# Modulation columns of two gated blocks moved into the down slabs of three earlier blocks

## The chip, the cores and the metric

The program runs on one core of one Trainium2 chip. The metric is the device time of one execution in microseconds (us), taken over several runs of which the median counts. All times in this document are in us unless they are marked ns.

The engines go by the names of the profile: PE is the matrix engine, PEld its weight loads, DVE the vector engine, ACT the scalar engine, POOL the general engine, SP the queue that issues the weight transfers. Each engine takes its own instructions in the order in which they are written, and they wait for one another by semaphores.

## The reference

Two network blocks follow one another on 512 tokens of width 1024. The first has two layers, each of them a mixer and a convolutional feed-forward part. The second has two layers with gated feed-forward parts on both sides of a mixer, and scales, shifts and gates all its norms by a modulation vector `m` that hangs on a small input `c` (and, for the 256 context tokens of its first layer, on `c_ctx`):

```python
def second_block(x, c, ctx, c_ctx, w_mod, b_mod, norm_g, ffn_w13, ffn_w2, ...):
    silu_c, silu_cc = jax.nn.silu(c), jax.nn.silu(c_ctx)
    for i in range(2):
        m = (silu_c @ w_mod[i] + b_mod[i]).reshape(b, 1, 9, d)          # d = 1024
        if i == 0:
            mc = (silu_cc @ w_mod[i] + b_mod[i]).reshape(1, 1, 9, d)
            cs = half_ffn(ctx, norm_g[i, 0], mc[:, :, 0], mc[:, :, 1], mc[:, :, 2], ffn_w13[i, 0], ffn_w2[i, 0])
        x = half_ffn(x, norm_g[i, 0], m[:, :, 0], m[:, :, 1], m[:, :, 2], ffn_w13[i, 0], ffn_w2[i, 0])
        ...                                                             # mixer with m[3:6], second half_ffn with m[6:9]

def half_ffn(x, g, shift, scale, gate, w13, w2):
    return x + 0.5 * gate * swiglu(rms_norm(x, g) * (1 + scale) + shift, w13, w2)
```

The modulation vector of both layers has 2 x 9 x 1024 entries. The kernel cuts it into 144 blocks of 128 entries.

## The kernel before

**Slabs.** Every large product runs over weight slabs of 128 x 2048 values, 1 MB each, in one long stream. For a slab, SP loads `raw` (two buffers), ACT rounds it to `whi`, DVE and POOL subtract to get `wlo`, and PE multiplies in three passes (`h_hi*whi`, `h_lo*whi`, `h_hi*wlo`). The split of slab s+2 is made when PE has finished slab s (`slab_done`), so that it has the whole of slab s+1 to be ready. These splits are `split_next`: ACT L1111 and L1113, DVE L1738 and L1743, POOL L2564. SP may load the next slab into a `raw` buffer once its split is done (`wlo_done`, `wlo_pool_done`).

**Blocks.** A feed-forward block (`ffn`) has 34 slabs: 8 and 8 up slabs, 4 down slabs, 6 up slabs, 4 down slabs, and a last round of 4 shorter down slabs. An up slab gives one of 22 column chunks of the hidden layer (`chunk`); a down slab gives 256 columns of the output, which DVE adds to `x` (`residual`, L1876 without a gate and L1878 with one). The two rounds of 4 down slabs are in `round_`, and the work after them (`early`) comes before the last round. The blocks in order are: `conv0`, `conv1` (convolutional), `ctx_ffn` (the context tokens), and the gated `ffn00`, `ffn01`, `ffn10`, `ffn11`.

**Modulation.** A modulation column is one block of 128 entries for one of the two inputs. ACT issues the load of 512 KB into one of two buffers `mraw` (`mod_load`, L1257), DVE multiplies it with the input's row `crow` and sums along the row into `modT` (`mod_column`, L1890: the product goes to an unused accumulator bank, and an accumulator read follows). `mod_load` waits on `mod_col` until the column that used the same buffer is done. There are 188 columns: 44 blocks for both inputs, in `conv0` and `conv1`, two columns a chunk; and 100 blocks for one input, two a chunk, in `ffn00` (44), `ffn01` (44) and the last six chunks of `ffn10` (12). After the second round of a block, `mod_bias` waits for its columns and adds the bias (L1901); `adapt` (L1911, L1915) makes scales and gates of them.

**The end of `conv1`.** There the `early` work on DVE is `before_last_round`: `adapt`, then seven adds (L1767, `add_square`) that sum the squares of the context tokens for their norm `ctx0`; ACT makes the squares (L1127, `ctx_squares`). PE needs that sum in the middle of the last round:

```python
            def last_round(name, T, after=None):
                s = slab_of(name, 30)
                for i in range(4):
                    ...
                    slab_out(s + i, (s + i) % 2, mid_hi[:, 0], mid_lo[:, 0], 6, T,
                             split0=SPLIT[name][0] + 16 if i == 0 else None)
                    if after and i == 0:
                        stat(after, 0)
```

With `after="ctx0"`, `stat` (L524) waits for the last add and multiplies the sums with a matrix of ones; PE's second short slab stands behind it. The other blocks end in `last_halved`, where the first such product comes after the third slab.

Of the kernel before, what the change touches and what calls it, by code (L numbers as in the profile page):

```python
# [166 lines left out]
for _name, _k in [("eps", 1), ("norm_mix", 16), ("norm_ffn", 16), ("conv_w", 2 * 3 * 2 * FC), ("conv_b", 2 * 2 * FC),  # L167
# [24 lines left out]

MOD = {"conv0": (0, 0, 1, 0), "conv1": (0, FC, 1, 2 * FC), "ffn00": (0, 2 * FC, 2, 4 * FC),
       "ffn01": (0, 4 * FC, 2, 6 * FC), "ffn10": (16, 6 * FC, 2, 8 * FC)}
NBLOCK = 2 * N_MOD * DC

def build(nc, w_rank, stream, mod_stream, c_rows, params, xT, ctxT, keep, k_even, k_odd, k_a, w_a2, pool_w, w_spT, b_sp, out):  # L200
# [3 lines left out]
    with ExitStack() as es:  # L204
# [888 lines left out]
        def _(act):  # L1093
# [165 lines left out]
            def ffn(name, kind, T, layer, middle=None, early=None, each=None):  # L1259
                s0, n0 = slab_of(name), SPLIT[name][0]  # L1260
                def chunk(s, slot, c, i2, n, dst):

                    b = n % 2
                    g, v = acc[slot][0][:, 0:T], acc[slot][1][:, 0:T]
                    mods = name in MOD and c >= MOD[name][0]
                    if mods:
                        cm, m0, per, q0 = MOD[name]
                        m, q = m0 + per * (c - cm), q0 + 2 * (c - cm)
                    act.wait_ge(slab_done, s + 1 + i2)  # L1270
                    if kind == "conv":
                        wc = PC["conv_w"] + layer * 3 * 2 * FC
                        bc = PC["conv_b"] + layer * 2 * FC
                        act.wait_ge(stg_ready, n - 1 + i2)
                        A(cg[:, b, 0:T], g, ACT.Identity, scale=par[:, bass.ds(wc + 2 * 2 * FC + c + i2, 1)],
                          bias=par[:, bass.ds(bc + c + i2, 1)]).then_inc(center_done, 1)
                        A(cv[:, b, 0:T], v, ACT.Identity, scale=par[:, bass.ds(wc + 2 * 2 * FC + FC + c + i2, 1)],
                          bias=par[:, bass.ds(bc + FC + c + i2, 1)]).then_inc(center_done, 1)
                    else:
                        act.wait_ge(stg_ready, n - 1 + i2)  # L1280
                        if T == CTX:
# [12 lines left out]
                    if mods and per == 2 and m + 2 < NBLOCK:  # L1294
                        mod_load(m + 2, q + 1, i2, per)

                def silu_table():
                    if T == CTX:
                        A(small[:, 63:64], par[:, PC["eps"]:PC["eps"] + 1], ACT.Silu)

                def up(s, c0, cnt, slot_mid, between=None):
                    assert (n0 + c0) % 2 == 0

                    tail = 2 if name in MOD and MOD[name][1] + MOD[name][2] * (c0 + cnt - MOD[name][0]) == NBLOCK else 0
# [5 lines left out]
                    with act.Fori(0, (cnt - tail) // 2 - 1) as i:  # L1310
# [4 lines left out]
                    for j in range(cnt - tail, cnt):  # L1315
                        chunk(s + j, (s + j) % 2, c0 + j, 0, n0 + c0 + j, mid_hi[:, slot_mid, j, 0:T])

                up(s0, 0, 8, 0, middle)
                up(s0 + 8, 8, 8, 1)
                for i in range(4):  # L1320
                    split_next(s0 + 16 + i)
                    if each:
                        each(i)

                up(s0 + 20, 16, 6, 0)
                for i in range(4):
                    split_next(s0 + 26 + i)
                    if each:
                        each(4 + i)
                if early:  # L1330
                    early()
# [389 lines left out]
        def _(dve):  # L1721
# [158 lines left out]
                    ins.then_inc(x_written, 1)  # L1880
                split_next(s[0] + i)

            def mod_column(name, q, i2=0):

                cm, m0, per, q0 = MOD[name]
                m, w = (m0 + (q - q0) // 2, q % 2) if per == 1 else (m0 + q - q0, 0)
# [3 lines left out]
                V.scalar_tensor_tensor(out=flat[3], in0=mraw[:, m % 2], scalar=1.0, in1=crow[:, w], op0=ALU.mult,  # L1890
                                       op1=ALU.mult, accum_out=modT[:, bass.ds(m + per * i2, 1), w])\
                    .then_inc(mod_col, 1)

            def mod_bias(name):

                cm, m0, per, q0 = MOD[name]
                n = per * (FC - cm)
                dve.wait_ge(mod_col, q0 + 2 * (FC - cm))
                b0 = PC["b_mod"] + m0
                for w in range(2 if per == 1 else 1):  # L1900
                    link(V.tensor_tensor(modT[:, m0:m0 + n, w], modT[:, m0:m0 + n, w], par[:, b0:b0 + n], ALU.add))  # L1901

            adapted = [0]

# [15 lines left out]
            def ffn(name, kind, T, layer, gate, middle=None, early=None, each=None):  # L1920
                s0, n0 = slab_of(name), SPLIT[name][0]
                def chunk(s, slot, c, i2, n):
# [32 lines left out]
                    if name in MOD and c >= MOD[name][0]:  # L1955
                        q = MOD[name][3] + 2 * (c - MOD[name][0])
                        mod_column(name, q, i2)
                        mod_column(name, q + 1, i2)

                def up(s, c0, cnt, between=None):  # L1960
                    for j in range(2):
# [7 lines left out]
                def round_(s, r):  # L1969
                    for i in range(4):  # L1970
                        residual((s, i), (name, r), T, gate)
                        if each:
                            each(4 * r + i)

# [780 lines left out]
def modulation_stream(w_mod):  # L2755

    w = np.asarray(w_mod).reshape(2, D, N_MOD * DC, P).transpose(0, 2, 3, 1)
    return np.ascontiguousarray(w).reshape(NBLOCK, P, D)

def parameter_table(i):
# [91 lines left out]
```

## Time and profile before

| | |
|---|---|
| time of 3 runs | 3283.88, 3285.17, 3287.81; median 3285.17 |
| span of the profiled execution | 3280.4 |
| that execution's own time | not shown apart; the median of the runs is 4.8 above the span |
| PE busy | 3236.6 (99%) |
| DVE, ACT, POOL busy | 1923.8 (59%), 1276.6 (39%), 784.2 (24%) |
| the chain that ended last | PE 96%, DVE 2%, issue 1%, ACT 1% |

The span runs from the first to the last instruction of one profiled execution. The chain that ended last is followed back from the last instruction, at each step to what released it; its shares tell on which engine the time lies. Busy shares are means over stages; what a stage can gain or lose is read from its own rows.

### The profile page before, as it was taken

What the parts mean: (1) busy time and instruction counts of PE and PEld (TensorE: products, weight loads), DVE (VectorE), ACT (ScalarE), POOL (GpSimd) and SP (SyncE); (2) the same over time, 40 slices, a digit from 0 to 9 for tenths busy, and PEclk for the clock granted to TensorE, in tenths of its full rate; (3) what the DMA queues carried; (4) which work ended last, traced back from release to release, by engine and by line L of the source; (5) the groups of instructions that cost most, each with busy time, mean ns of one, the idle gap of its engine ahead of it and who ended that gap; (6) DMA issues with size and microseconds to landing.
All of it is one profiled execution on the core that took longest, in us unless ns stands there. A gap on an engine that the chain in (4) does not pass through costs nothing.

```text
span 3280.4 us, 47114 instructions
## 1 busy us (share of the span) xinstructions
PE 3236.6 (99%) x16830; PEld 2741.2 (84%) x16830; DVE 1923.8 (59%) x2564; ACT 1276.6 (39%) x1957; POOL 784.2 (24%) x491
## 2 busy tenths in 40 slices
PE   8989999999999999999999999999999999999999
PEld 6769888888888888898888878888898888898887
DVE  6467766554577666777645686665562355363333
ACT  5364433364554333643222465322242223442221
POOL 1111222111112222423323131332223231113321
PEclk9999999999999999999999999999999999999999
DMA  4213434331234333555544311453422242322222
GB/s 155 78 33 112 143 130 137 107 105 59 84 109 155 134 128 117 190 182 194 192 146 173 126 40 65 160 199 136 159 103 103 90 173 103 103 91 96 97 100 93
DMA packets 70186, 401.61 MB, mean 122 GB/s; under 512 B 7680, under 2 KB 10384, under 8 KB 31632
## 3 DMA queue, kind: packets, MB, share of 16 engines
q1 hardware_dynamic: 46544, 317.80, 27.4%
q10 hardware_dynamic: 23488, 81.73, 7.2%
q8 instruction: 99, 1.62, 0.2%
q14 instruction: 55, 0.45, 0.0%
HBM read 397.41 MB, written 2.10 MB: 122 GB/s over the span
## 4 chain that ended last, share of the span: by engine, by line
PE 96%; DVE 2%; issue 1%; ACT 1%; DMA 0%; DVEq 0%; SPq 0%; ACTq 0%
PE banks L590 23%; PE banks L591 23%; PE banks L592 23%; PE banks L499 3%; PE banks L500 3%; PE banks L501 3%; PE banks L588 2%; PE banks L631 1%; PE banks L633 1%; PE banks L632 1%; PE banks L587 1%; PE banks L914 1%; PE banks L580 1%; PE banks L581 1%; PE banks L582 1%
## 5 line engine op out<-in xcount | busy, mean ns | idle before, releaser
L2564 POOL TENSOR_TENSOR wlo<-raw,whi 128x512 fp32r<-128x512 f32 (+1 forms) x281 | 439.9, 1565 | 2134.4 <-ACT whi L1111 2134.4
L590 PE MATMUL banks<-h_hi,whi 128*128 128x512 f32 x2400 | 940.5, 392 | 2.1 <-DVE h_lo L2534 0.9
L592 PE MATMUL banks<-h_hi,wlo 128*128 128x512 f32 x2400 | 934.1, 389 | 0.0
L591 PE MATMUL banks<-h_lo,whi 128*128 128x512 f32 x2400 | 934.0, 389 | 0.0
L590 PEld LDWEIGHTS banks<-h_hi,whi 128*128 128x128 f32 x2400 | 450.5, 188 | 102.2 <-issue 7.4
L591 PEld LDWEIGHTS banks<-h_lo,whi 128*128 128x128 f32 x2400 | 450.5, 188 | 94.2 <-issue 2.2
L592 PEld LDWEIGHTS banks<-h_hi,wlo 128*128 128x128 f32 x2400 | 450.5, 188 | 93.9
L1111 ACT ACTIVATE whi<-raw 128x1024 fp32r<-128x1024 f32 (+1 forms) x281 | 294.8, 1049 | 600.6 <-PE banks L592 517.7
L1743 DVE TENSOR_TENSOR wlo<-raw,whi 128x1024 fp32r<-128x1024 f32 (+1 forms) x281 | 442.3, 1574 | 36.5 <-ACT whi L1113 36.4
L590 PE MATMUL banks<-mid_hi,whi 128*128 128x512 f32 x960 | 373.7, 389 | 0.0
L592 PE MATMUL banks<-mid_hi,wlo 128*128 128x512 f32 x960 | 373.5, 389 | 0.0
L591 PE MATMUL banks<-mid_lo,whi 128*128 128x512 f32 x960 | 373.4, 389 | 0.0
L1890 DVE SCALAR_TENSOR_TENSOR banks<-mraw,crow 128x1024 f32<-128x1024 f32 x188 | 318.6, 1695 | 15.5 <-DVE banks L1890 12.7
L1738 DVE TENSOR_TENSOR wlo<-raw,whi 128x512 fp32r<-128x512 f32 (+1 forms) x277 | 254.6, 919 | 103.7 <-ACT whi L1111 96.4
L1952 DVE TENSOR_TENSOR stg<-sg,banks 128x512 f32<-128x512 f32 x88 | 60.5, 688 | 423.2 <-ACT sg L1285 423.2
L1285 ACT ACTIVATE sg<-banks 128x512 f32<-128x512 f32 x88 | 52.7, 599 | 634.3 <-PE banks L592 618.6
L2611 POOL TENSOR_TENSOR mid_lo<-stg,mid_hi 128x512 f32 x132 | 257.4, 1950 | 162.6 <-ACT mid_hi L1293 162.6
L1113 ACT ACTIVATE whi<-raw 128x1024 fp32r<-128x1024 f32 (+1 forms) x281 | 280.8, 999 | 0.0
L1878 DVE SCALAR_TENSOR_TENSOR x<-banks,gates,x 128x512 f32<-128x512 f32 x92 | 64.9, 746 | 259.3 <-PE banks L592 246.9
L592 PEld LDWEIGHTS banks<-mid_hi,wlo 128*128 128x128 f32 x960 | 180.2, 188 | 37.6
L590 PEld LDWEIGHTS banks<-mid_hi,whi 128*128 128x128 f32 x960 | 180.2, 188 | 37.5
L591 PEld LDWEIGHTS banks<-mid_lo,whi 128*128 128x128 f32 x960 | 180.2, 188 | 37.2
(350 smaller groups left out, 4663.1 us busy)
## 6 DMA issues: line engine op xcount, KB each, us to landing
raw<-stream SPq DMA_DIRECT2D x297, 1024.0 KB, 4.8
mraw<-mod_stream ACTq DMA_DIRECT2D x144, 512.0 KB, 3.5
x<-xT SPq DMA_DIRECT2D x8, 256.0 KB, 6.9
out<-x SPq DMA_DIRECT2D x8, 256.0 KB, 2.1
ka<-k_a ACTq DMA_DIRECT2D x1, 1600.0 KB, 7.2
ko<-k_odd ACTq DMA_DIRECT2D x1, 1152.0 KB, 5.5
raw<-stream SPq DMA_DIRECT2D x2, 512.0 KB, 5.9
crow<-c_rows ACTq DMA_DIRECT2D x1, 1024.0 KB, 4.9
```

Source lines behind the costliest of these rows:

```text
L499: mm(o, hi, r_hi, start=first, stop=False)
L500: mm(o, hi, r_lo, start=False, stop=False)
L590: mm(o, hi, a_hi[:, kc, 0:T], start=(kc == 0), stop=False)
L591: mm(o, hi, a_lo[:, kc, 0:T], start=False, stop=False)
L592: last = mm(o, lo, a_hi[:, kc, 0:T], start=False, stop=(kc == K - 1))
L1111: A(whi[:, s % 2, 0:mid], raw[:, s % 2, 0:mid], ACT.Copy).then_inc(whi_half, 1)
L1113: A(whi[:, s % 2, mid:end], raw[:, s % 2, mid:end], ACT.Copy).then_inc(whi_done, 1)
L1738: V.tensor_tensor(wlo[:, s % 2, w], raw[:, s % 2, w], whi[:, s % 2, w].bitcast(F32), ALU.subtract)
L1743: V.tensor_tensor(wlo[:, s % 2, w], raw[:, s % 2, w], whi[:, s % 2, w].bitcast(F32), ALU.subtract).then_inc(wlo_done, 1)
L1890: V.scalar_tensor_tensor(out=flat[3], in0=mraw[:, m % 2], scalar=1.0, in1=crow[:, w], op0=ALU.mult, op1=ALU.mult, accum_out=modT[:, bass.d ...
L2564: G.tensor_tensor(wlo[:, slot, 0:wd], raw[:, slot, 0:wd], whi[:, slot, 0:wd].bitcast(F32), ALU.subtract)\
L2611: G.tensor_tensor(dst, stg[:, (n0 + c0 + j) % 2, 0:T].unsqueeze(1), mid_hi[:, slot_mid, bass.ds(2 * i + j, 1), 0:T].bitcast(F32), ALU.subt ...
```

## The change

The 56 blocks that `ffn01` and `ffn10` had are computed earlier. Each of the eight down slabs of the two rounds of `conv0` and of `conv1` takes two of them, and each of the eight of `ffn00` takes three (2 x 16 + 24 = 56). `ffn01` and `ffn10` have no columns any more. The number of columns stays 188, and so does the number of loads, 144. The blocks lie in the stream in the order in which they are now used (`MOD_ORDER`). In a down slab DVE does its columns behind the residual adds and the split, and ACT issues the loads behind its split. `mod_bias` has one more add in each of its three blocks, and is gone from the two others. On ACT an unrolled pair of chunks at the end of `ffn10` goes back into the loop.

```diff
-MOD = {"conv0": (0, 0, 1, 0), "conv1": (0, FC, 1, 2 * FC), "ffn00": (0, 2 * FC, 2, 4 * FC),
-       "ffn01": (0, 4 * FC, 2, 6 * FC), "ffn10": (16, 6 * FC, 2, 8 * FC)}
+MOD = {"conv0": (0, 1, 2 * FC, 2), "conv1": (FC, 1, 2 * FC + 16, 2), "ffn00": (2 * FC + 32, 2, 4 * FC + 32, 3)}
...
 ACT, in ffn:
+                def down_mods(i):
+                    if name in MOD:
+                        m, q = MOD_AT[name, "down", i]
+                        for j in range(MOD[name][3]):
+                            if m + j + 1 < NBLOCK:
+                                mod_load(m + j + 1, q + j, 0, 0)
...
                 for i in range(4):
                     split_next(s0 + 26 + i)
+                    down_mods(4 + i)
                     if each:
                         each(4 + i)
...
 DVE:
             def mod_bias(name):
-                dve.wait_ge(mod_col, q0 + 2 * (FC - cm))
+                up_at, per, down_at, each = MOD[name]
+                dve.wait_ge(mod_col, MOD_END[name])
+                for m0, n, ws in ((up_at, per * FC, 2 if per == 1 else 1), (down_at, 8 * each, 1)):
...
                 def round_(s, r):
                     for i in range(4):
                         residual((s, i), (name, r), T, gate)
+                        if name in MOD:
+                            m, q = MOD_AT[name, "down", 4 * r + i]
+                            for j in range(MOD[name][3]):
+                                mod_column(m + j, q + j, 0)
                         if each:
                             each(4 * r + i)
```

On DVE, at the end of `conv1`, the rows from the last down slab of the second round to the first of the last round stood like this:

```order
L1876 TENSOR_TENSOR x<-banks,x 128x512 x2
L1738 TENSOR_TENSOR wlo<-raw,whi 128x512
L1743 TENSOR_TENSOR wlo<-raw,whi 128x512
L1901 TENSOR_TENSOR modT<-modT,par 128x22 x2
L1911 SCALAR_TENSOR_TENSOR modA<-modT,par 128x8 x4
L1915 TENSOR_SCALAR gates<-modT 128x8 x2
L1767 TENSOR_TENSOR ss<-ss,sq 128x256 x7
L1876 TENSOR_TENSOR x<-banks,x 128x512 x2
```

and stand like this now (`residual` is L1894, the split L1756 and L1761, the column L1907, the bias L1918, the seven adds L1785):

```order
L1894 TENSOR_TENSOR x<-banks,x 128x512 x2
L1756 TENSOR_TENSOR wlo<-raw,whi 128x512
L1761 TENSOR_TENSOR wlo<-raw,whi 128x512
L1907 SCALAR_TENSOR_TENSOR banks,modT<-mraw,crow 128x1024 x2
L1918 TENSOR_TENSOR modT<-modT,par 128x22 x2
L1918 TENSOR_TENSOR modT<-modT,par 128x16
L1928 SCALAR_TENSOR_TENSOR modA<-modT,par 128x8 x4
L1932 TENSOR_SCALAR gates<-modT 128x8 x2
L1785 TENSOR_TENSOR ss<-ss,sq 128x256 x7
L1894 TENSOR_TENSOR x<-banks,x 128x512 x2
```

Two columns and one bias add stand ahead of the seven adds.

On ACT, at the same place, the rows now are these (the split is L1124 and L1126, the load L1270, the squares of the context L1140); before, the rows L1270 were not there:

```order
L1124 ACTIVATE whi<-raw 128x1024
L1126 ACTIVATE whi<-raw 128x512
L1270 DMA mraw<-mod_stream 128x1024 x2
L1140 ACTIVATE ss<-cx 128x256
L1140 ACTIVATE sq<-cx 128x256 x7
L1150 ACT_TABLE_LOAD
```

Two loads, of which the second waits for a column of the same slab, now stand ahead of the squares.

On DVE, at the end of `ffn00`, the rows from the last down slab of the second round to the first split of the last round now are:

```order
L1896 SCALAR_TENSOR_TENSOR x<-banks,gates,x 128x512 x2
L1756 TENSOR_TENSOR wlo<-raw,whi 128x512
L1761 TENSOR_TENSOR wlo<-raw,whi 128x512
L1907 SCALAR_TENSOR_TENSOR banks,modT<-mraw,crow 128x1024 x3
L1918 TENSOR_TENSOR modT<-modT,par 128x44
L1918 TENSOR_TENSOR modT<-modT,par 128x24
L1928 SCALAR_TENSOR_TENSOR modA<-modT,par 128x8
L1932 TENSOR_SCALAR gates<-modT 128x8 x2
L1896 SCALAR_TENSOR_TENSOR x<-banks,gates,x 128x512 x2
```

Three columns and a bias add stand there that were not in this place before.

## Rows read from the trace of the kernel before

**Rows 1.** Page: busy time, share and instructions of each engine.

```profile
PE 3236.6 (99%) x16830; PEld 2741.2 (84%) x16830; DVE 1923.8 (59%) x2564; ACT 1276.6 (39%) x1957; POOL 784.2 (24%) x491
```

**Rows 2.** Windows, ffn01 and ffn10: length; PE, PEld, DVE, ACT, POOL busy (x); clock; DMA.

```profile
2040.00:2400.00 360.00, 360.00 (x1739) 304.56 (x1738) 213.06 (x245) 102.34 (x141) 103.41 (x55) 1.00 0.45 159
2400.00:2760.00 360.00, 360.00 (x1739) 304.56 (x1739) 159.87 (x187) 104.39 (x146) 102.40 (x56) 1.00 0.32 114
```

**Rows 3.** Timeline of PE, end of conv1: start, length, what, number.

```profile
1275.14 0.39 PE L591 MATMUL banks<-mid_lo,whi 128*128 128x512 f32 x1
1275.36 0.39 PE L592 MATMUL banks<-mid_hi,wlo 128*128 128x512 f32 x1
1275.81 0.70 PE L524 MATMUL banks<-ss,kp 128*128 128x256 f32 x2
```

**Rows 4.** Timeline of DVE at the same place; in brackets idle before, and releaser.

```profile
1267.63 1.29 DVE L1876 TENSOR_TENSOR x<-banks,x 128x512 f32<-128x512 f32 x2 [7.05 <-PE banks L592]
...
1269.43 1.78 DVE L1743 TENSOR_TENSOR wlo<-raw,whi 128x512 fp32r<-128x512 f32 x1
1271.14 0.39 DVE L1901 TENSOR_TENSOR modT<-modT,par 128x22 f32<-128x22 f32 x2
...
1272.15 3.61 DVE L1767 TENSOR_TENSOR ss<-ss,sq 128x256 f32<-128x256 f32 x7
1275.79 1.29 DVE L1876 TENSOR_TENSOR x<-banks,x 128x512 f32<-128x512 f32 x2
```

**Rows 5.** Timeline of DVE: the two columns of a chunk of conv0.

```profile
303.38 1.22 DVE L1890 SCALAR_TENSOR_TENSOR banks<-mraw,crow 128x1024 f32<-128x1024 f32 x1
...
304.77 2.07 DVE L1890 SCALAR_TENSOR_TENSOR banks<-mraw,crow 128x1024 f32<-128x1024 f32 x1
```

**Rows 6.** Timeline of POOL, beside that chunk and at the end of conv1.

```profile
304.33 1.42 POOL L2611 TENSOR_TENSOR mid_lo<-stg,mid_hi 128x512 f32 x1 [3.22 <-ACT mid_hi L1293]
...
1268.83 1.84 POOL L2564 TENSOR_TENSOR wlo<-raw,whi 128x512 fp32r<-128x512 f32 x1 [8.80 <-ACT whi L1111]
```

**Rows 7.** The tile mraw: columns (min, median, max in ns), loads to landing.

```profile
L1890 DVE SCALAR_TENSOR_TENSOR banks<-mraw,crow x188: 1222/1593/2323, 303.4 to 2702.7; 128x1024 f32<-128x1024 f32 x188
...
DMA to landing us min/median/max: 3.2/3.5/5.2
```

**Rows 8.** Timeline of ACT, end of conv1.

```profile
1269.48 0.71 ACT L1127 ACTIVATE sq<-cx 128x256 f32<-128x256 f32 x2
1272.67 2.54 ACT L1127 ACTIVATE sq<-cx 128x256 f32<-128x256 f32 x5 [2.48 <-DVE ss L1767]
```

**Rows 9.** Timeline of DVE, end of conv0.

```profile
611.40 0.39 DVE L1901 TENSOR_TENSOR modT<-modT,par 128x22 f32<-128x22 f32 x2
616.11 1.29 DVE L1876 TENSOR_TENSOR x<-banks,x 128x512 f32<-128x512 f32 x2 [4.32 <-PE banks L592]
```

**Rows 10.** Timeline of DVE, down slabs of ffn00's second round and after.

```profile
1784.59 1.41 DVE L1878 SCALAR_TENSOR_TENSOR x<-banks,gates,x 128x512 f32<-128x512 f32 x2 [2.55 <-PE banks L592]
...
1787.56 1.21 DVE L1743 TENSOR_TENSOR wlo<-raw,whi 128x1024 fp32r<-128x1024 f32 x1
1795.47 1.41 DVE L1878 SCALAR_TENSOR_TENSOR x<-banks,gates,x 128x512 f32<-128x512 f32 x2 [6.70 <-PE banks L592]
...
1820.80 0.19 DVE L1901 TENSOR_TENSOR modT<-modT,par 128x44 f32<-128x44 f32 x1
...
1825.44 1.41 DVE L1878 SCALAR_TENSOR_TENSOR x<-banks,gates,x 128x512 f32<-128x512 f32 x2 [4.10 <-issue]
```

**Rows 11.** Timeline of PE, first matmul of the third short slab of ffn00.

```profile
1833.35 0.28 PE L499 MATMUL banks<-mid_hi,whi 128*128 128x256 f32 x1
```

**Rows 12.** Windows around waits of PE, columns as in rows 2.

```profile
198.00:210.00 12.00, 9.89 (x52) 7.98 (x54) 8.63 (x21) 6.32 (x20) 2.54 (x2) 0.72 0.00 1
213.00:219.00 6.00, 4.45 (x24) 3.68 (x25) 4.39 (x12) 2.17 (x9) 0.38 (x1) 0.72 0.00 0
...
930.00:939.00 9.00, 5.57 (x43) 5.11 (x42) 7.82 (x17) 5.71 (x12) 1.81 (x1) 1.00 0.41 145
1895.00:1899.00 4.00, 1.94 (x9) 1.33 (x8) 2.32 (x5) 3.66 (x9) 0.00 (x0) 1.00 0.39 145
```

More of the change, by code:

```diff
@@ L190 @@
 CONV_CH = {"conv0": 0, "conv1": FC}
-MOD = {"conv0": (0, 0, 1, 0), "conv1": (0, FC, 1, 2 * FC), "ffn00": (0, 2 * FC, 2, 4 * FC),
-       "ffn01": (0, 4 * FC, 2, 6 * FC), "ffn10": (16, 6 * FC, 2, 8 * FC)}
 NBLOCK = 2 * N_MOD * DC
+MOD = {"conv0": (0, 1, 2 * FC, 2), "conv1": (FC, 1, 2 * FC + 16, 2), "ffn00": (2 * FC + 32, 2, 4 * FC + 32, 3)}
+MOD_ORDER, MOD_AT, MOD_END = [], {}, {}
+_q = 0
+for _name, (_up, _per, _down, _each) in MOD.items():
+    for _c0, _c1, _r in ((0, 16, 0), (16, FC, 1)):
+        for _c in range(_c0, _c1):
+            MOD_AT[_name, "up", _c] = (len(MOD_ORDER), _q)
+            MOD_ORDER += [_up + _per * _c + _i for _i in range(_per)]
+            _q += 2
+        for _i in range(4 * _r, 4 * _r + 4):
+            MOD_AT[_name, "down", _i] = (len(MOD_ORDER), _q)
+            MOD_ORDER += [_down + _each * _i + _j for _j in range(_each)]
+            _q += _each
+    MOD_END[_name] = _q
+assert sorted(MOD_ORDER) == list(range(NBLOCK))
 def build(nc, w_rank, stream, mod_stream, c_rows, params, xT, ctxT, keep, k_even, k_odd, k_a, w_a2, pool_w, w_spT, b_sp, out):
@@ L1265, in chunk @@
                     g, v = acc[slot][0][:, 0:T], acc[slot][1][:, 0:T]
-                    mods = name in MOD and c >= MOD[name][0]
+                    mods = name in MOD
                     if mods:
-                        cm, m0, per, q0 = MOD[name]
-                        m, q = m0 + per * (c - cm), q0 + 2 * (c - cm)
+                        per, (m, q) = MOD[name][1], MOD_AT[name, "up", c]
                     act.wait_ge(slab_done, s + 1 + i2)
@@ L1293, in chunk @@
                     A(dst, stg[:, b, 0:T], ACT.Copy).then_inc(hi_done, 1)
-                    if mods and per == 2 and m + 2 < NBLOCK:
+                    if mods and per == 2:
                         mod_load(m + 2, q + 1, i2, per)
@@ L1302, in up @@
                     assert (n0 + c0) % 2 == 0
-                    tail = 2 if name in MOD and MOD[name][1] + MOD[name][2] * (c0 + cnt - MOD[name][0]) == NBLOCK else 0
                     silu_table()
@@ L1309, in up @@
                         between()
-                    with act.Fori(0, (cnt - tail) // 2 - 1) as i:
+                    with act.Fori(0, cnt // 2 - 1) as i:
                         silu_table()
@@ L1314, in up @@
                                   mid_hi[:, slot_mid, bass.ds(2 * i + 2 + j, 1), 0:T])
-                    for j in range(cnt - tail, cnt):
-                        chunk(s + j, (s + j) % 2, c0 + j, 0, n0 + c0 + j, mid_hi[:, slot_mid, j, 0:T])
+                def down_mods(i):
[4 more added lines that the diff above has]
+                                mod_load(m + j + 1, q + j, 0, 0)
                 up(s0, 0, 8, 0, middle)
@@ L1321, in ffn @@
                     split_next(s0 + 16 + i)
+                    down_mods(i)
                     if each:
@@ L1881, in residual, with mod_column @@
                 split_next(s[0] + i)
-            def mod_column(name, q, i2=0):
-                cm, m0, per, q0 = MOD[name]
-                m, w = (m0 + (q - q0) // 2, q % 2) if per == 1 else (m0 + q - q0, 0)
+            def mod_column(m, q, w, i2=0, per=0):
+                block = MOD_ORDER[m]
                 dve.wait_ge(mod_loaded[m % 2], 16 * (m // 2 + 1) + 8 * per * i2)
@@ L1890, in mod_column @@
                 V.scalar_tensor_tensor(out=flat[3], in0=mraw[:, m % 2], scalar=1.0, in1=crow[:, w], op0=ALU.mult,
-                                       op1=ALU.mult, accum_out=modT[:, bass.ds(m + per * i2, 1), w])\
+                                       op1=ALU.mult, accum_out=modT[:, bass.ds(block + per * i2, 1), w])\
                     .then_inc(mod_col, 1)
             def mod_bias(name):
-                cm, m0, per, q0 = MOD[name]
-                n = per * (FC - cm)
-                dve.wait_ge(mod_col, q0 + 2 * (FC - cm))
-                b0 = PC["b_mod"] + m0
-                for w in range(2 if per == 1 else 1):
-                    link(V.tensor_tensor(modT[:, m0:m0 + n, w], modT[:, m0:m0 + n, w], par[:, b0:b0 + n], ALU.add))
+                up_at, per, down_at, each = MOD[name]
+                dve.wait_ge(mod_col, MOD_END[name])
+                for m0, n, ws in ((up_at, per * FC, 2 if per == 1 else 1), (down_at, 8 * each, 1)):
+                    b0 = PC["b_mod"] + m0
+                    for w in range(ws):
+                        link(V.tensor_tensor(modT[:, m0:m0 + n, w], modT[:, m0:m0 + n, w], par[:, b0:b0 + n], ALU.add))
             adapted = [0]
@@ L1954, in chunk @@
                         split_next(s, i2, halves=(1,) if T == CTX else (0, 1))
[L1955 to L1958, printed above, removed]
+                    if name in MOD:
+                        per, (m, q) = MOD[name][1], MOD_AT[name, "up", c]
+                        mod_column(m, q, 0, i2, per)
+                        if per == 1:
+                            mod_column(m, q + 1, 1, i2, per)
+                        else:
+                            mod_column(m + 1, q + 1, 0, i2, per)
                 def up(s, c0, cnt, between=None):
@@ L1971, in round_ @@
                         residual((s, i), (name, r), T, gate)
+                        if name in MOD:
+                            m, q = MOD_AT[name, "down", 4 * r + i]
+                            for j in range(MOD[name][3]):
+                                mod_column(m + j, q + j, 0)
                         if each:
@@ L2757, in modulation_stream @@
     w = np.asarray(w_mod).reshape(2, D, N_MOD * DC, P).transpose(0, 2, 3, 1)
-    return np.ascontiguousarray(w).reshape(NBLOCK, P, D)
+    return np.ascontiguousarray(w.reshape(NBLOCK, P, D)[MOD_ORDER])
 def parameter_table(i):
```

## The prediction

> **What bounds the kernel now.** I read the busy line of the page first: PE is busy 99% of the span, DVE 59% [rows 1]. A change that moves work between stretches of DVE can therefore gain only where PE waits for DVE or ACT, and can lose only where it makes PE wait. So I read two things: whether PE waits in the blocks that lose their columns, and how late DVE and ACT may be at each place that gets some.
>
> The first is quickly told. In the windows over most of `ffn01` and `ffn10` PE is busy in all of 360.00 and 360.00, at full clock [rows 2]. DVE has 213.06 of work in the first and 159.87 in the second, and PE takes no notice of the difference. What DVE is spared there is worth nothing in time. In the dense stretches the matmuls start 0.22 to 0.23 apart, from 1275.14 to 1275.36 in one pair [rows 3]; a long slab of 48 of them takes 10.88, the distance of two residuals (1784.59 and 1795.47) [rows 10].
>
> The second: the place to look at is the end of `conv1`. The seven adds of the context's squares run on DVE from 1272.15 for 3.61, so to 1275.76 [rows 4], and PE starts the product that waits for them at 1275.81 [rows 3]. The matmul before it began at 1275.36, so the next could have begun at 1275.59: PE already waits 0.2 there. There is no slack at this place at all. The adds themselves stand in DVE's order behind the residual, the split (1269.43 for 1.78) and the bias add at 1271.14 [rows 4], with no idle time between, and that is exactly where the change puts two columns.
>
> **The change part by part.**
>
> *A column.* Two columns in a row without a loop: the first starts at 303.38, the second at 304.77, so 1.39 a column with its accumulator read and the wait for the one before [rows 5]. The second takes 2.07 instead of 1.22 because POOL works from 304.33 on [rows 6]. Over all columns the range is 1.222 to 2.323 [rows 7].
>
> *The end of conv1.* POOL's only work in that slab runs from 1268.83 for 1.84, to 1270.67 [rows 6], and the first column would start at 1271.14. So I take the fast value for both: 2 x 1.39 = 2.78. The load of the second is issued behind ACT's split of the slab that ended at 1267.63, and lands 3.5 later by the median, at about 1271.6 (latest about 1273.3 with the maximum of 5.2) [rows 4, 7]; it is wanted at 1271.14 + 1.39 = 1272.53, so it is there. The bias add has one more part: 0.39 / 2 = 0.20 [rows 4]. Sum on DVE: 2.78 + 0.20 = 2.98. The adds would end at 1278.74 instead of 1275.76, and PE, which has nothing else in its order, waits. ACT's second new load waits until the first column is done, about 1272.5, and the context squares stand behind it; but it needs only three squares ahead, 0.71 for two of them, and then goes in step with the adds as it does now (five squares from 1272.67, released by DVE) [rows 8]. So ACT adds nothing. Behind the product everything at this place hangs on PE or on the adds, the residual at 1275.79 too [rows 4], and is shifted as a whole. Nothing later takes the time back, since PE's later work is as long as before. **Cost: 3.0.** Bounds: two fastest columns without their gaps and the bias add, 2 x 1.22 + 0.2 = 2.6; two slowest with the gap of 0.17, 2 x (2.32 + 0.17) + 0.2 = 5.2.
>
> *The end of conv0.* The same two columns and the third bias part. DVE is done with the split at 611.40 and then has nothing but the bias until 616.11 [rows 9]. 611.40 + 2.78 + 0.59 = 614.8. Cost 0, with 1.3 to spare. The first product of the norm comes only after the third short slab there. Beyond 616.1 a delay would first eat the time of the split for the third short slab, so even two slow columns (to 617.0) cost nothing.
>
> *The other down slabs of conv0 and conv1.* Residual and split take 4.18 in `ffn00` (1784.59 to 1787.56 + 1.21) [rows 10], and less without gates; two columns make it 7.0 of 10.88. Cost 0.
>
> *The down slabs of ffn00.* Three columns. The first two follow the split at once: 4.18 + 2.78 = 6.96. The third has its load issued when the first column is done, at 4.18 + 1.39 = 5.57, and it lands at about 9.1; the column ends at 10.5, within 10.88. So DVE does not fall behind from slab to slab, and the split for the next slab, on which PE waits, stands ahead of the columns and is ready 6.7 before it is needed. SP's load waits for the split alone and keeps its place; POOL has no part in the columns. ACT waits for the second column, until about 7.0, and has its next work at 10.88. Cost 0.
>
> *The end of ffn00.* After the last slab of the second round the split is done at 1820.80 [rows 10]. Third load issued at 1822.2, landed at 1825.7, column done at 1827.1; bias and `adapt` take at most 1.0 (1271.14 to 1272.15 in `conv1`, with more parts) [rows 4], so 1828.1. The residual that now starts at 1825.44 [rows 10] is 2.7 late. It and the split behind it take at most 4.18, to 1832.3. PE wants this split at 1833.35 [rows 11]. Cost 0, but with the thinnest cover of all: 1.1. If the load took its longest, 1.7 more, PE would wait about 0.6. SP's load into the buffer that this split frees also starts up to 2.7 later; it has until the splits of the next block's first slabs, which are two short slabs away.
>
> *ffn01 and ffn10.* 56 columns leave, 56 x 1.39 = 78 of DVE's work at least; PE had no wait [rows 2]. Gain 0.
>
> **Sum.** 0 + 3.0 + 0 + 0 = 3.0 on the profiled execution: 3280.4 to 3283.4 in span. The median of the runs, 3285.2, is 4.8 above the span; with the same remainder the time is 3288.2. A difference of 0.2%, about what can be told from no change, is 6.6.
>
> **The rivals.**
>
 The Trainium skill (TensorE: Matmul & The Clock Gate, section "HAM oscillation") speaks against such waits: PE that waits between dense groups can start the next group at the low clock, and so pays twice. The trace bears that out in thin work only.
>
> *ffn00 falls behind (the other side: slower beyond 0.2%).* If every column took 2.48 and each third load 5.2, a slab's chain would be 4.18 + 2.48 + 5.2 + 2.48 = 14.3, so 3.5 behind per slab, 14 after four, against a cover of 6.7: 7 a round, 14 in all, 3302. It is decided by the length of the chain: above about 13 a slab the loss together with the 3.0 goes beyond 0.2%; below 12.5 it costs nothing. Against it: POOL is done when the columns begin, and the median load gives 10.5.
>
> *The change costs nothing.* If the adds had been waiting for ACT's squares rather than for DVE, or if DVE gained elsewhere ahead of them, the 3.0 would be hidden: 3285.2. Against it: DVE has no gap before the adds [rows 4], and ACT has three squares done by 1270.2 [rows 8].
>
> *It gets faster.* That would need a wait of PE in the two blocks that are relieved. There is none [rows 2], so at most some tenths: 3285.
>
> **How the numbers follow.** The forecast, 3.0 at the end of `conv1` and full clock: 0.53. The clock falls: 0.24 (0.18 for 1.7, 0.06 for 3.4). No cost: 0.11. `ffn00` falls behind: 0.08. Faster: 0.04. The predicted time is the likeliest, 3288.2. The range goes from 3284.0, which takes in the case without cost with the spread of its runs, to 3291.0, which takes in the clock's fall at 1.7 and a slow column (the upper bound of 5.2 gives 3290.4); it leaves out the worst clock case, the `ffn00` case and a real gain. Slower than 0.2% come out `ffn00`'s case for the most part and half of the worst clock case: 0.10. Faster by over 0.2%: 0.03. Same: 0.87.
>
> **What would show it.** In the new trace the seven adds at the end of `conv1` should end about 3 later against the residual of the slab before, PE should wait some 3.2 in front of the product that was L524, and be full in `conv0`, `ffn00`, `ffn01` and `ffn10`. The columns in down slabs should be 1.39 apart in pairs, and the third in `ffn00` should stand some 2 behind the second. A clock below 1.00 just behind that wait means the first rival. A wait of PE in front of a down slab of `ffn00` or of its third short slab means the second. The prediction is wrong if PE does not wait at that product, or if it waits at a place that I have given as free.

## The result, and the profile after

| | before | after |
|---|---|---|
| median of 20 runs each | 3284.59 (3278.33 to 3287.81) | 3288.67 (3284.08 to 3293.28) |
| ratio of the two | | 1.0015 [1.0009, 1.0021] |
| span of the profiled execution | 3280.4 | 3287.8 (its own time 3289.65) |

The kernel is slower by some 4 us: 4.1 as a difference of medians, 3.0 to 6.9 by the interval of the ratio. That is beyond the runs' noise, and about 0.15%, inside the 0.2% that the prediction took as what can be told from no change (the upper end of the interval is 0.21%). 3288.67 lies 0.5 from the predicted 3288.2.

The page's first part of the kernel after (busy us, share of the span, instructions):

```profile
PE 3241.4 (99%) x16830; PEld 2745.6 (84%) x16830; DVE 1888.4 (57%) x2565; ACT 1276.9 (39%) x1957; POOL 785.1 (24%) x491
```

Against [rows 1] DVE has lost 35 us of work (1923.8 before). The columns account for 29 of them: the 188 took 318.6 before and take 289.6 now, 1.54 each in the mean instead of 1.69. The time did not follow. The windows of the kernel after over most of `conv0`, `conv1`, `ffn00`, `ffn01` and `ffn10` (length, then busy time of each engine, granted clock, DMA) show why:

```profile
283.00:640.00 357.00, 357.00 (x1714) 301.59 (x1714) 263.68 (x359) 133.28 (x182) 79.02 (x56) 1.00 0.44 153
948.00:1278.00 330.00, 330.00 (x1526) 276.18 (x1525) 245.41 (x330) 120.65 (x163) 72.92 (x52) 1.00 0.45 157
1506.00:1846.00 340.00, 340.00 (x1527) 282.70 (x1526) 224.76 (x268) 95.52 (x121) 103.08 (x55) 1.00 0.55 200
2046.00:2406.00 360.00, 360.00 (x1739) 304.65 (x1738) 134.09 (x156) 101.74 (x141) 103.20 (x55) 1.00 0.26 94
2406.00:2766.00 360.00, 360.00 (x1739) 304.65 (x1738) 137.17 (x162) 103.58 (x146) 103.08 (x56) 1.00 0.28 99
```

PE is full in all of them. In `ffn01` DVE fell from 213.06 to 134.09 and PE is as full as it was [rows 2]: the relief bought nothing, as forecast.

The end of `conv1` is where the time goes. The timeline of DVE there, kernel after (start, duration, line, operation, count, and in brackets the idle time before it and its releaser):

```profile
1270.85 1.29 DVE L1894 TENSOR_TENSOR x<-banks,x 128x512 f32<-128x512 f32 x2 [4.70 <-PE banks L605]
...
1272.65 1.78 DVE L1761 TENSOR_TENSOR wlo<-raw,whi 128x512 fp32r<-128x512 f32 x1
1274.36 1.22 DVE L1907 SCALAR_TENSOR_TENSOR banks<-mraw,crow 128x1024 f32<-128x1024 f32 x1
...
1275.74 1.23 DVE L1907 SCALAR_TENSOR_TENSOR banks<-mraw,crow 128x1024 f32<-128x1024 f32 x1
...
1277.07 0.61 DVE L1918 TENSOR_TENSOR modT<-modT,par 128x22 f32<-128x22 f32 x3
...
1278.30 3.60 DVE L1785 TENSOR_TENSOR ss<-ss,sq 128x256 f32<-128x256 f32 x7
1281.82 1.28 DVE L1894 TENSOR_TENSOR x<-banks,x 128x512 f32<-128x512 f32 x2
```

and that of PE:

```profile
1278.58 0.39 PE L605 MATMUL banks<-mid_hi,wlo 128*128 128x512 f32 x1
1281.96 0.70 PE L537 MATMUL banks<-ss,kp 128*128 128x256 f32 x2 [2.99 <-DVE ss L1785]
```

The columns are 1.38 apart and there is no idle time on DVE. The adds begin 1278.30 - 1270.85 = 7.45 behind the residual; before it was 1272.15 - 1267.63 = 4.52 [rows 4]. That is 2.93 later. The product starts 1281.96 - 1278.58 = 3.38 behind the last matmul of the slab, where it was 1275.81 - 1275.36 = 0.45 [rows 3]: again 2.93.

The two profiled spans differ by 7.4, which is more than 2.93. The rest lies for the most part at the granted clock, in stages where the edit changes nothing. In the kernel before, the clock was low in two windows of the opening stage [rows 12]. Windows of the kernel after, in that stage, at two later ones of thin work, and around the new wait:

```profile
190.00:196.00 6.00, 4.69 (x29) 3.73 (x26) 4.35 (x14) 3.24 (x11) 0.00 (x0) 0.72 0.01 3
...
214.00:220.00 6.00, 6.00 (x34) 4.70 (x34) 3.74 (x11) 2.94 (x11) 0.00 (x0) 0.72 0.01 3
...
224.00:234.00 10.00, 8.53 (x36) 7.32 (x37) 4.08 (x7) 5.49 (x10) 1.78 (x1) 0.66 0.23 82
940.00:948.00 8.00, 7.20 (x47) 7.23 (x48) 7.14 (x20) 3.82 (x10) 0.00 (x0) 0.79 0.31 125
1903.00:1910.00 7.00, 5.56 (x19) 4.46 (x20) 3.62 (x8) 3.21 (x8) 0.00 (x0) 0.76 0.40 150
1278.00:1282.00 4.00, 1.01 (x6) 0.51 (x4) 3.34 (x12) 2.71 (x6) 0.00 (x0) 1.00 0.50 199
1282.00:1288.00 6.00, 6.00 (x27) 4.99 (x28) 5.15 (x8) 4.80 (x9) 1.80 (x1) 1.00 0.17 26
```

A mean of 0.72 over 6.00 means that 0.28 x 6 = 1.7 were lost to the lower level of 1.2 GHz. Summed that way, the execution before lost 3.4 + 1.7 = 5.1, the one after 1.7 + 1.7 + 3.4 + 1.7 + 1.7 = 10.2. So 2.9 + 5.1 = 8.0 against the 7.4 that were measured. The 0.6 left over is not accounted for; the sum is an upper bound, since PE was not busy throughout these windows (5.56 of 7.00 in the one from 1903), and a low clock costs nothing while PE waits. Behind the new wait the clock stayed at 1.00 in this execution (the last two rows).

### The profile page after: what moved, and what is told of

Read it like the earlier page. It is cut to its first block, busy times and chain, and to the rows that moved or that the text cites. A ratio compares the mean times of both kernels' runs of the same rounds, so it can differ in the third digit from the quotient of the medians.

```text
span 3287.8 us, 46977 instructions
## 1 busy us (share of the span) xinstructions
PE 3241.4 (99%) x16830; PEld 2745.6 (84%) x16830; DVE 1888.4 (57%) x2565; ACT 1276.9 (39%) x1957; POOL 785.1 (24%) x491
## 4 chain that ended last, share of the span: by engine, by line
PE 96%; DVE 2%; issue 1%; ACT 1%; DMA 0%; DVEq 0%; SPq 0%; ACTq 0%
PE banks L603 23%; PE banks L604 23%; PE banks L605 23%; PE banks L512 3%; PE banks L513 3%; PE banks L514 3%; PE banks L601 2%; PE banks L644 1%; PE banks L646 1%; PE banks L645 1%; PE banks L600 1%; PE banks L927 1%; PE banks L593 1%; PE banks L594 1%; PE banks L595 1%
## 5 line engine op out<-in xcount | busy, mean ns | idle before, releaser
L1124 ACT ACTIVATE whi<-raw 128x1024 fp32r<-128x1024 f32 (+1 forms) x281 | 294.9, 1049 | 596.7 <-PE banks L605 513.7
L1761 DVE TENSOR_TENSOR wlo<-raw,whi 128x1024 fp32r<-128x1024 f32 (+1 forms) x281 | 442.5, 1575 | 37.3 <-ACT whi L1126 37.2
L1907 DVE SCALAR_TENSOR_TENSOR banks<-mraw,crow 128x1024 f32<-128x1024 f32 x188 | 289.6, 1541 | 44.5 <-DMA mraw<-mod_stream 31.8
L1756 DVE TENSOR_TENSOR wlo<-raw,whi 128x512 fp32r<-128x512 f32 (+1 forms) x277 | 247.4, 893 | 103.7 <-ACT whi L1124 96.3
L1126 ACT ACTIVATE whi<-raw 128x1024 fp32r<-128x1024 f32 (+1 forms) x281 | 280.8, 999 | 0.0
```

Of the source, the lines that this page charges most:

```text
L1124: A(whi[:, s % 2, 0:mid], raw[:, s % 2, 0:mid], ACT.Copy).then_inc(whi_half, 1)
L1126: A(whi[:, s % 2, mid:end], raw[:, s % 2, mid:end], ACT.Copy).then_inc(whi_done, 1)
L1756: V.tensor_tensor(wlo[:, s % 2, w], raw[:, s % 2, w], whi[:, s % 2, w].bitcast(F32), ALU.subtract)
L1761: V.tensor_tensor(wlo[:, s % 2, w], raw[:, s % 2, w], whi[:, s % 2, w].bitcast(F32), ALU.subtract).then_inc(wlo_done, 1)
```

## The experiments

All are edits of the changed kernel. For the first four the counts per down slab were put into a table, one entry for each of the eight slabs of a block, with the same 56 columns in all:

```diff
-MOD = {"conv0": (0, 1, 2 * FC, 2), "conv1": (FC, 1, 2 * FC + 16, 2), "ffn00": (2 * FC + 32, 2, 4 * FC + 32, 3)}
+DOWN = {"conv0": (2,) * 8, "conv1": ..., "ffn00": ...}
...
-                            for j in range(MOD[name][3]):
+                            for j in range(DOWN[name][4 * r + i]):
                                 mod_column(m + j, q + j, 0)
```

In the table, the time without the clock is the mean over the runs of (time - (1 - granted clock of the run) x span); the clock of a run is listed to three places, so one run is good to 1.6 and the means to 0.2 to 0.5. The formula also takes off a low clock that fell into a wait of PE, where it cost nothing (in e2 and e3 below). "Before there" is the same mean for the kernel before, run beside them; for the runs of it beside the first row no clock is listed. A +- is the standard error of a mean. The kernel before has a median of 3283.74 for e1 to e4 (22 runs) and of 3281.84 for e5 to e8 (29 runs).

| kernel | runs | median | ratio to before, 95% | mean without the clock | before there |
|---|---|---|---|---|---|
| after | 20 | 3288.67 | 1.0015 [1.0009, 1.0021] | 3279.55 | |
| e1_last_none | 11 | 3285.76 | 1.0006 [0.9997, 1.0015] | 3276.02 | 3276.34 |
| e2_last_four | 5 | 3297.38 | 1.0044 [1.003, 1.0057] | 3282.15 | 3276.34 |
| e3_ffn00_four | 6 | 3293.23 | 1.0033 [1.0021, 1.0045] | 3283.03 | 3276.34 |
| e4_none_adds_first | 11 | 3284.81 | 1.0004 [0.9995, 1.0013] | 3276.06 | 3276.34 |
| e5_fill | 11 | 3287.03 | 1.0016 [1.0007, 1.0025] | 3279.61 | 3276.69 |
| e6_adds_ahead | 12 | 3281.37 | 1.0001 [0.9992, 1.0009] | 3276.55 | 3276.69 |
| e7_again | 11 | 3287.73 | 1.0017 [1.0008, 1.0026] | 3279.65 | 3276.69 |
| e8_again | 1 | 3290.63 | | | |

**e1: no columns in the last slab of conv1** (counts 3, 2, 2, 2, 3, 2, 2, 0 there).

> The last down slab of conv1's second round has no column; its two go to two earlier down slabs of conv1 (3, 2, 2, 2, 3, 2, 2, 0). Theory (the columns stand ahead of the seven adds, and PE waits for the adds): PE's wait ahead of the product of the context's sums falls from 3.15 us to about 0.4 (the 0.2 of the kernel before and 0.2 for the third part of the bias add), and the time is about 2.7 us below the changed kernel and within 1 us of the kernel before. Rival (the loss comes from the heavier transfers and the late DVE in ffn00, or from the clock): the wait shrinks but the time stays about 4 us above the kernel before.

The timeline of PE:

```profile
1275.30 0.39 PE L606 MATMUL banks<-mid_hi,wlo 128*128 128x512 f32 x1
1275.96 0.70 PE L538 MATMUL banks<-ss,kp 128*128 128x256 f32 x2 [0.27 <-DVE ss L1786]
```

The product follows 0.66 behind the matmul before it, near the 0.45 of before; the extra 0.2 is the third part of the bias add. Without the clock the time is that of before, 3276.02 +- 0.37 against 3276.34 +- 0.27. So the two columns of one slab, out of 56, carry the whole loss outside the clock, and three columns in other slabs of `conv1` cost nothing. As they were measured the times show it less sharply: the median is 2.9 below the changed kernel, as forecast, but 2.0 above the kernel before, outside the 1 us that was forecast and not clear of the noise (ratio 0.9997 to 1.0015). By the measure of the table the difference is clock, and where e1 lost it is not known: its one profile lost as much as that of the kernel before, 5.1.

**e2: four columns in that slab** (counts 2, 1, 1, 2, 2, 2, 2, 4). If the columns ahead of the adds are the cost, doubling them must more than double it, since the third has to wait for a load.

> The last down slab of conv1's second round has four columns instead of two, earlier ones fewer (2, 1, 1, 2, 2, 2, 2, 4). Theory: the third and fourth column wait for loads that are issued when the first and the second are done; with the 5.2 us that such loads took in ffn00 the adds begin about 9.6 us later than in the kernel before, PE waits about 9.8 us ahead of the product, and the clock falls behind it for 3.4 to 6.8 us, so 1.7 to 3.4 us more: 11 to 13 us above the kernel before, 8 above the changed one. With loads of 3.5 us it would be 7.9 us of shift. Rival (the place does not set the time): no more than 1 us from the changed kernel.

The timeline of DVE, and that of PE:

```profile
1272.35 1.23 DVE L1908 SCALAR_TENSOR_TENSOR banks<-mraw,crow 128x1024 f32<-128x1024 f32 x1
...
1277.49 1.23 DVE L1908 SCALAR_TENSOR_TENSOR banks<-mraw,crow 128x1024 f32<-128x1024 f32 x1 [3.85 <-DMA mraw<-mod_stream]
...
1281.45 3.60 DVE L1786 TENSOR_TENSOR ss<-ss,sq 128x256 f32<-128x256 f32 x7
```

```profile
1275.19 0.39 PE L606 MATMUL banks<-mid_hi,wlo 128*128 128x512 f32 x1
1285.10 1.22 PE L538 MATMUL banks<-ss,kp 128*128 128x256 f32 x2 [9.52 <-DVE ss L1786]
...
1286.55 0.63 PE L605 MATMUL banks<-mid_lo,whi 128*128 128x512 f32 x1
1286.97 0.63 PE L606 MATMUL banks<-mid_hi,wlo 128*128 128x512 f32 x1
```

From start to start it is now 1285.10 - 1275.19 = 9.91; PE's idle time in it is 9.52, where 9.8 were forecast. The matmuls behind it are 0.42 apart instead of 0.23: over 1279 to 1290 the mean granted clock is 0.53. The median is 13.6 above the kernel before and the mean of the five runs 12.9 +- 1.5, where 11 to 13 were forecast. (The mean without the clock is too low here: the clock was already low during the wait, where that costs nothing, and the formula takes it off all the same.)

**e3: four columns in each down slab of ffn00** (and 8 instead of 16 in `conv1`, none in its last slab). It asks where `ffn00`'s cover ends.

> Four columns in each down slab of ffn00 instead of three, in conv1 one each (2, 1, 1, 1, 1, 1, 1, 0), so that the end of conv1 is without columns. Theory (cover of 6.7 us a round): a slab's chain on DVE is 4.1 + 1.4 + 5.2 + 2 x 1.4 = 13.5 us against 10.88, so DVE falls 2.7 us behind per slab, 10.7 after four; PE begins to wait in the fourth slab of each round, about 1.4 us and then 2.7 us ahead of the up slab that follows, and as much or more in front of the short slabs: 8 to 12 us above the kernel before. Rival (the loads of a third and fourth column overlap, or the cover is larger): no wait of PE in ffn00, and a time within 1 us of the kernel before.

The timeline of PE at its two waits:

```profile
1731.60 0.39 PE L606 MATMUL banks<-h_hi,wlo 128*128 128x512 f32 x1
1733.05 0.47 PE L604 MATMUL banks<-h_hi,whi 128*128 128x512 f32 x1 [1.06 <-DVE wlo L1762]
```

```profile
1836.28 0.39 PE L606 MATMUL banks<-mid_hi,wlo 128*128 128x512 f32 x1
1841.42 0.55 PE L513 MATMUL banks<-mid_hi,whi 128*128 128x256 f32 x1 [4.75 <-issue]
```

and that of DVE, from the second slab of the first round to its first work after that round:

```profile
1691.35 1.41 DVE L1897 SCALAR_TENSOR_TENSOR x<-banks,gates,x 128x512 f32<-128x512 f32 x2
...
1729.23 0.68 DVE L1970 TENSOR_TENSOR stg<-sg,banks 128x512 f32<-128x512 f32 x1
```

Residuals on DVE in the first round started at 1677.62, 1691.35, 1703.51 and 1715.82, and the work after them at 1729.23. The four chains took 13.7, 12.2, 12.3 and 13.4, so 12.9 in the mean, where 13.5 were forecast and PE's slab takes 10.88. After four slabs DVE was 1729.23 - 1677.62 - 4 x 10.88 = 8.1 behind, 1.4 more than the cover of 6.7. PE paid 1.45 - 0.23 = 1.2 behind the first round, and 5.14 - 0.23 = 4.9 at the third short slab of the end, where the split was done only at 1841.3. Together 6.1, and without the clock the time is 3283.03 - 3276.34 = 6.7 above before; the median is 9.5 above, inside the 8 to 12 that were forecast, so some 3 of that is clock. So a fourth column breaks `ffn00`, at the end most, where the forecast had placed its thinnest cover. At three columns it holds, but barely: of the eight profiles with three columns a slab (after, e1, e2 and e4 to e8) one has a wait of PE there, of 0.7 (e7, below).

**e4: as e1, with the seven adds ahead of the bias add and `adapt`.** It takes away the 0.2 that PE waited before the change too.

> As with no column in conv1's last down slab, and the seven adds now stand ahead of the bias adds and of the scales and gates. Theory: the adds end before PE has finished its first short slab, PE goes to the product without a wait (0.23 us from start to start), and 0.2 us are gained on the kernel before, which times can't show: within 1 us of the kernel before, 3 to 4 us below the changed kernel. Rival (DVE's later work at this place is as tight as the adds): a new wait of about 1 us ahead of the fourth short slab.

```profile
1276.77 0.40 PE L606 MATMUL banks<-mid_hi,wlo 128*128 128x512 f32 x1
1277.00 0.60 PE L538 MATMUL banks<-ss,kp 128*128 128x256 f32 x2
```

The wait is gone in that timeline of PE, and no other came in its place. The time without the clock is that of e1 and of before; the median is 1.1 above before, which the noise allows (0.9995 to 1.0013). A gain of 0.2 to 0.4 cannot be measured here.

**e5: the wait filled.** The changed kernel with 13 matmuls more, whose result nobody reads, in front of the product. It tells whether the wait costs only its 3 us, or also the clock behind it.

```diff
                     if after and i == 0:
+                        for _ in range(13 if after == "ctx0" else 0):
+                            mm(aux[1][:], ident_r[:], h_hi[:, 0, :], start=True, stop=True)
                         stat(after, 0)
```

> The changed kernel, with 13 extra products on PE (128x512, into a bank that nobody reads) between conv1's first short slab and the product of the context's sums; 13 x 0.227 = 2.95 us of PE's wait of 3.15 are filled with work that leads nowhere. Theory A (the wait itself is the cost, and sometimes the clock falls in it): the product still begins about 3.1 us late, the clock stays at 2.4 GHz behind it, and the time is 0.5 to 1.5 us below the changed kernel, that is about 3 us above the kernel before. Theory B (the clock never falls there): the same time as the changed kernel. If the adds did not set the time of the product, the fill would add up to 3 us.

**e7 and e8: the changed kernel again**, beside the fill and once more for a profile, to see how the clock fares behind the wait in other executions.

> The changed kernel unchanged, beside the other kernels of this call on the same chip. Theory: 3.0 to 5 us above the kernel before, of which 3.0 is the wait at the product and the rest the clock; the wait in the trace is again 3.1 to 3.2 us, whether or not the clock falls in it.

> The changed kernel once more, one profile: the wait at the product is 3.1 to 3.2 us again; whether the clock falls behind it is left to this execution (I give it 4 in 10).

The timeline of PE in e5, and windows on both sides of the product:

```profile
1274.88 3.19 PE L697 MATMUL banks<-h_hi,ident_r 128*128 128x512 f32 x13
1278.01 0.70 PE L537 MATMUL banks<-ss,kp 128*128 128x256 f32 x2
```

```profile
1274.00:1278.00 4.00, 4.00 (x18) 2.97 (x16) 3.34 (x13) 2.66 (x6) 0.00 (x0) 1.00 0.53 215
1278.00:1284.00 6.00, 6.00 (x27) 5.00 (x27) 5.16 (x8) 4.80 (x9) 1.80 (x1) 1.00 0.04 8
```

Windows of e7 (product at 1278.97):

```profile
1275.00:1278.00 3.00, 0.98 (x5) 0.48 (x3) 2.45 (x10) 1.72 (x5) 0.00 (x0) 1.00 0.64 265
1278.00:1284.00 6.00, 5.03 (x15) 4.04 (x16) 5.24 (x8) 5.05 (x8) 1.79 (x1) 0.72 0.00 0
1284.00:1290.00 6.00, 6.00 (x29) 4.93 (x28) 5.82 (x15) 3.78 (x8) 0.00 (x0) 1.00 0.50 176
```

Windows of e8 (product at 1281.03):

```profile
1280.00:1286.00 6.00, 4.97 (x15) 4.02 (x16) 5.22 (x8) 5.10 (x8) 1.79 (x1) 0.72 0.00 0
```

The last matmul ahead of the fill starts at 1274.65, so the product is 3.36 behind it, as late as without the fill (3.38): the fill goes wholly into the wait. In e7 and e8 the clock fell to its lower level close to the end of PE's wait (by narrower windows 0.8 behind the start of the product in e7, 0.2 ahead of it in e8) and stayed there long enough to lose 1.7. In the first profile of the same kernel it did not, and in the one profile with the wait filled it did not. The times do not settle how much that is on average, nor between theory A and theory B: the mean of e5 is 3286.78 +- 0.51, that of e7 3287.42 +- 0.65, so the fill gives back 0.6 +- 0.8. Against the kernel before both lie higher than was forecast: e7 by 5.9 in the median (3.0 to 5 were forecast) and e5 by 5.2 (about 3). Without the clock both are 3.0 above it, so the surplus is clock.

e7 also shows the cover at the end of `ffn00` used up. DVE and PE there:

```profile
1828.25 0.14 DVE L1907 DVE_READ_ACCUMULATOR banks<-mraw,crow 128x1 f32 x1
1834.15 1.23 DVE L1907 SCALAR_TENSOR_TENSOR banks<-mraw,crow 128x1024 f32<-128x1024 f32 x1 [5.76 <-DMA mraw<-mod_stream]
```

```profile
1838.04 0.39 PE L605 MATMUL banks<-mid_hi,wlo 128*128 128x512 f32 x1
1839.01 0.36 PE L512 MATMUL banks<-mid_hi,whi 128*128 128x256 f32 x1 [0.58 <-issue]
```

The third load was free to go when the first column was done (1826.99), and its column starts at 1834.15, 7.2 later. The split for the third short slab is done at 1838.9, and PE waits 0.97 - 0.23 = 0.7 for it.

**e6: the columns stay, the adds go ahead of them.** All 56 columns stand where the change put them; the seven adds, and ACT's squares that feed them, come ahead of the two columns of the last slab.

```diff
                         residual((s, i), (name, r), T, gate)
+                        if mid and (r, i) == (1, 3):
+                            mid()
                         if name in MOD:
```

> The changed kernel with its two columns in conv1's last down slab, but the seven adds on DVE (and the squares on ACT) now stand ahead of them. Theory: PE goes to the product without a wait; but residual, split, the context's norm units and the next residual on DVE start about 3 us later than in the kernel before, and its split for the fourth short slab, 1.6 us ahead of PE in that kernel, comes about 1 us after PE wants it: a wait of 0.9 to 1.4 us there, and a time about 1 us above the kernel before, 2 to 3 us below the changed kernel. Rival (only the order ahead of the product counts): no wait at all, equal to the kernel before.

The timeline of DVE:

```profile
1266.47 1.79 DVE L1762 TENSOR_TENSOR wlo<-raw,whi 128x512 fp32r<-128x512 f32 x1
1268.18 3.59 DVE L1786 TENSOR_TENSOR ss<-ss,sq 128x256 f32<-128x256 f32 x7
1271.69 1.23 DVE L1908 SCALAR_TENSOR_TENSOR banks<-mraw,crow 128x1024 f32<-128x1024 f32 x1
...
1275.64 1.29 DVE L1895 TENSOR_TENSOR x<-banks,x 128x512 f32<-128x512 f32 x2
1276.84 0.81 DVE L1757 TENSOR_TENSOR wlo<-raw,whi 128x512 fp32r<-128x512 f32 x1
1277.57 0.68 DVE L1762 TENSOR_TENSOR wlo<-raw,whi 128x512 fp32r<-128x512 f32 x1
...
1285.65 1.28 DVE L1895 TENSOR_TENSOR x<-banks,x 128x512 f32<-128x512 f32 x2
```

PE runs through the product. I had expected the delay to come out one place later, as a wait of 0.9 to 1.4 at the fourth short slab, and that was wrong. DVE takes 10.0 from this residual to the next one (1275.64 to 1285.65) where the changed kernel takes 11.8 (1281.82 to 1293.62). The difference lies in the split. Here it finds ACT's part done and takes 0.81 + 0.68; POOL's part of it runs from 1275.80 for 1.30 and is over before the second piece starts. In the changed kernel the split waits 0.66 for ACT and takes 0.69 + 1.79, the longer piece while POOL works from 1283.81 for 1.80. The time equals that of before, and is below the changed kernel's by 3279.65 - 3276.55 = 3.1 without the clock.

## Why the prediction was right

The place, the mechanism and the cost were right. That the time came within 0.5 is partly luck. The forecast added 3.0 to 3285.17, the median of three runs; 20 runs have it at 3284.59, 0.6 lower, and the measured difference is 4.1, 1.1 more than forecast. The two errors offset each other.

*The wait at the end of conv1, 3.0.* Right in place, mechanism and size: 2.98 forecast, 2.93 in both timelines, and 3279.65 - 3276.69 = 3.0 +- 0.4 as a difference of times without the clock, of kernels run side by side (e7). Shown by e1 and e4 (the loss goes with these two columns), by e2 (it grows with them) and by e6 (the columns stay, their order against the adds decides). That POOL would be idle then, and so the columns fast, held: 1.22 and 1.23.

*conv0's end, 0.* Right: the columns and the bias end at 616.45, and DVE then idles 1.39 ahead of the residual in the timeline after; forecast were 1.3 to spare.

*The down slabs of ffn00, 0.* Right in sum, but two terms in it were wrong and offset each other in part. The third load was too small: I took 3.5 for it, the median over all loads [rows 7]. Here it runs beside SP's load of the next slab, 1024 KB, which at the end of `ffn00` is issued at 1827.22. At the end of `ffn00` after the change the timeline of DVE has

```profile
1828.13 0.14 DVE L1907 DVE_READ_ACCUMULATOR banks<-mraw,crow 128x1 f32 x1
...
1833.75 1.41 DVE L1907 SCALAR_TENSOR_TENSOR banks<-mraw,crow 128x1024 f32<-128x1024 f32 x1 [4.08 <-DMA mraw<-mod_stream]
```

so the third column starts 1833.75 - 1828.27 = 5.5 behind the first one's end, and in e7 it was 7.2. Over all eight slabs of `ffn00` this distance was 5.0 to 6.0 in the profile after. Residual and split were too large: the 4.18 hold for the first slab of a round (4.1 in the profile after), and in the slabs where DVE comes late they took 2.5 to 3.2. So the distances of the residuals were 12.49, 10.58 and 10.72 in the first round and 11.76, 11.61 and 10.04 in the second, 11.2 in the mean where the forecast had 10.5 and PE's slab takes 10.88. DVE was never more than 1.6 behind by these starts, and the cover of 6.7 took it. The rival on the other side was built on these terms. Its lower point held in e3: below a chain of 12.5 it was to cost nothing, e3 had 12.9 in the mean, and PE began to pay.

*The end of ffn00, 0 with a cover of 1.1.* In the profile after 0.87 were left: the split is done at 1838.67, PE takes it at 1839.54. In e8 it was 0.18 (1839.86 and 1840.04). In e7 PE waited 0.7, near the 0.6 that was given for the longest load. The place was right, the term again too small.

*ffn01 and ffn10, 0.* Right, by the windows above.

*The clock falls in the wait.* This had 0.24 as a question of yes or no; it is one of each execution. Behind the new wait the clock stood at 1.00 in one profile and fell in two, for a loss of 1.7 each time, the price that was given. The Trainium skill (TensorE: Matmul & The Clock Gate, section "HAM oscillation") says that a wait between dense groups of matmuls may start the next group at the low clock; the rows of e7 and e8 agree, those of the first profile do not. How often it falls, and so its share in the mean, stays open. The wait is also not the only place: the changed kernel lost 8.9 +- 0.6 (after) and 7.8 +- 0.8 (e7) a run to the clock, the kernel before 6.7 +- 0.7 and 5.2 +- 0.7, but e1 without the wait lost 8.7 +- 0.5 and e5 with the wait filled 7.2 +- 0.6. (These are the means of (1 - granted clock) x span.) Why kernels without an idle PE at that place should lose more than the kernel before is not shown, and with this noise it may be chance.

*The remainder around the span, 4.8.* This was misread, though without effect on the time: span and remainder add up to the median of the three runs however they are split. The profiled run after has 3289.65 - 3287.8 = 1.8 around its span, and so have the other runs that list one. The other 3.0 of the 4.8 were, by that, the clock: the execution that was profiled had lost less to it than the median run. With the median of 20 runs the sum is 3284.59 + 3.0 = 3287.6; the measured 3288.67 lies 1.1 higher, which is of the size of the clock's falls, and not resolved further.

## What to carry to other kernels

Spare time on an engine is spent slab by slab, not on the average: where a product on the bounding engine already waits for the last of several pieces of work on another one, what is put ahead of that piece went into the time at full length here, and an order that puts it behind cost nothing (e6). Take a load's duration from rows with the same neighbours on the DMA queues as it will have, not from the median over the kernel. (That the neighbour makes it longer is read from the traces; no run here takes the neighbour away.) And before small differences are read off two profiles, take off what each lost to the granted clock.

## What the runs showed of the hardware

The spread of the runs is mostly the clock's. Of the 51 runs of the kernel before that list a clock, the 8 at 1.000 took 3277.6 to 3279.1, the 15 at 0.997 3284.5 to 3287.4; each of the kernels here spreads by some 5 to 10. In the profiles the falls lie mostly in thin work, and not at the same places in every execution, so that a change of 3 in 3280 shows better in the means with the clock taken off (good to 0.2 to 0.5) than in the medians.

A load of 512 KB lands after 3.1 at the least in `ffn00`, 3.8 by the median, and took 5.5 in the last slab of the profile after and 7.2 in e7, beside a load of 1024 KB on SP's queue. (The last two are from the end of the first column, when it could be issued, to the start of the third.)
